# Cached index keys: the ReLU of every odd group on VectorE, between the rounds of the prompt's selection

### What does this kernel compute?

```python
def indexer_select(q_i, w_i, k_i_all, q_pos, n_sel):
    rel = jax.nn.relu(jnp.einsum('bqhd,bsd->bqhs', q_i, k_i_all))
    score = jnp.einsum('bqh,bqhs->bqs', w_i, rel).astype(jnp.float32)
    key_pos = jnp.arange(k_i_all.shape[1], dtype=jnp.int32)
    score = jnp.where(key_pos[None, None, :] <= q_pos[None, :, None], score, -jnp.inf)
    _, idx = lax.top_k(score, n_sel)
    valid = idx <= q_pos[None, :, None]
    return idx, valid
```

### Which lines change?

ScalarE does the ReLU of the even groups and of the last, short one (G = 16) alone. The ReLU of an odd group G is a `tensor_scalar` with a maximum against 0 on VectorE, from bank 7 into `relu2`. VectorE's program has it at fixed places: behind round m of token tile t, by the table `relu_after`, for example behind (3, 8) for group 15. The ReLUs of odd groups count on a semaphore of their own, and TensorE's waits in `products` and `row_product` go by the semaphore of the group's parity. All other lines are as before.

```diff
@@ -256,7 +256,7 @@
         ws_ready = sem("ws_ready"); ws_zero = sem("ws_zero"); ws_tr = sem("ws_tr"); wsel_ready = sem("wsel_ready"); qs_ready = sem("qs_ready")
         pidx_ready = sem("pidx_ready"); kx_in = [sem(f"kx_in{i}") for i in range(NKX)]
         kx_tr = sem("kx_tr"); kt_ev = sem("kt_ev"); kq_mm = sem("kq_mm")
-        sc_relu = sem("sc_relu"); sc_row = sem("sc_row"); sc_out = sem("sc_out"); bm_ready = sem("bm_ready")
+        sc_relu = sem("even_groups_relu"); sc_relu2 = sem("odd_groups_relu"); sc_row = sem("sc_row"); sc_out = sem("sc_out"); bm_ready = sem("bm_ready")
         kv_tr = sem("kv_tr"); kv_ev = sem("kv_ev"); qb_ready = sem("qb_ready")
         al_mm = sem("al_mm"); al_bias = sem("al_bias"); al_max = sem("al_max"); al_exp = sem("al_exp")
         p_ready = sem("p_ready"); at_tr = sem("at_tr"); at_ev = sem("at_ev"); av_mm = sem("av_mm"); av_mix = sem("av_mix")
@@ -685,7 +685,7 @@
                 if G >= 2:
                     act.wait_ge(sc_row, G - 1)
                 w = T if G < 16 else 2
-                nc.scalar.activation((wiT, relu2)[G % 2][:, 0:w], bank[6 + G % 2][:, 0:w], ACT.Relu).then_inc(sc_relu, 1)
+                nc.scalar.activation(wiT[:, 0:w], bank[6][:, 0:w], ACT.Relu).then_inc(sc_relu, 1)
 
             for u in range(4):
                 keys_out(u)
@@ -693,7 +693,8 @@
                 for u in range(4 * G + 4, 4 * G + 7):
                     if u < 64:
                         keys_out(u)
-                relu_group(G)
+                if G % 2 == 0:
+                    relu_group(G)
                 if G < 15:
                     keys_out(4 * G + 7)
             relu_group(16)
@@ -1155,11 +1156,21 @@
                 e = bm[:, SEG[t] + P * t:SEG[t] + P * t + P]
                 link(v_.tensor_tensor(e, e, ctri[:, :], ALU.add))
 
+            def relu_odd(G):
+
+                dve.wait_ge(kq_mm, G + 1)
+                if G >= 2:
+                    dve.wait_ge(sc_row, G - 1)
+                v_.tensor_scalar(relu2[:, :], bank[7][:, :], 0.0, None, ALU.max).then_inc(sc_relu2, 1)
+
+            relu_after = {(1, 4): 1, (1, 11): 3, (2, 1): 5, (2, 6): 7, (2, 11): 9, (3, 0): 11, (3, 4): 13, (3, 8): 15}
             for t in range(1, QT):
                 r = bm[:, SEG[t]:SEG[t] + P * (t + 1)]
-                for _ in range(SELP // 8):
+                for m in range(SELP // 8):
                     link(v_.max(top8[:, :], r))
                     link(v_.match_replace(r, top8[:, :], r, TAKEN))
+                    if (t, m) in relu_after:
+                        relu_odd(relu_after[t, m])
                 link(v_.tensor_scalar(r, r, TAKEN / 2, NEG, ALU.is_gt, ALU.mult))
             v_.tensor_copy(bm[:, SEG[0]:SEG[0] + P], ctri[:, :]).then_inc(bm_ready, 1)
 
@@ -1690,7 +1701,7 @@
 
                 pe.wait_ge(kt_ev, 4 * G + 4)
                 if G >= 2:
-                    pe.wait_ge(sc_relu, G - 1)
+                    pe.wait_ge((sc_relu, sc_relu2)[G % 2], G // 2)
                 for j in range(4):
                     last = mm(bank[6 + G % 2][32 * j:32 * j + 32, :], qs[:, 4 * (G // 2 % 2) + j, :], kT[:, (4 * G + j) % 8, :],
                               start=True, stop=True, tile_position=(0, 32 * j))
@@ -1699,7 +1710,7 @@
             def row_product(G):
 
                 s, g, half = G // 4, G // 2 % 2, G % 2
-                pe.wait_ge(sc_relu, G + 1)
+                pe.wait_ge((sc_relu, sc_relu2)[G % 2], G // 2 + 1)
                 if G < 2:
                     pe.wait_ge(si_acc, i)
                 mm(bank[half][32 * half:32 * half + NS * SEC, :], wsel[:, g, NS * SEC * s:NS * SEC * s + NS * SEC],
@@ -1722,14 +1733,14 @@
             row_product(14)
             row_product(15)
 
-            pe.wait_ge(sc_relu, 15)
+            pe.wait_ge(sc_relu, 8)
             for g in range(2):
                 for j in range(4):
                     b = 4 * g + j
                     last = mm(bank[6][32 * j:32 * j + 32, g:g + 1], qs[:, b, :], kiT[:, T + b:T + b + 1],
                               start=True, stop=True, tile_position=(0, 32 * j))
             last.then_inc(kq_mm, 1)
-            pe.wait_ge(sc_relu, 17)
+            pe.wait_ge(sc_relu, 9)
             for g in range(2):
                 last = mm(bank[2][0:NS * SEC, 0:1], wsel[:, g, NS * SEC * 3:NS * SEC * 4], wiT[:, g:g + 1],
                           start=(g == 0), stop=(g == 1))
```

### Where does the old version spend its time?

The page is one execution under the profiler, slowest core; times in us unless marked ns, Lnnn a source line. Parts: engine busy times, 40 slices in busy tenths (PEclk is TensorE's granted clock), DMA queues, the critical chain, the costliest instruction groups (busy, mean ns, idle before and its releaser), DMA issues.

```text
span 1205.6 us, 21917 instructions
## 1 busy us (share of the span) xinstructions
PE 1172.8 (97%) x9159; PEld 1111.0 (92%) x9159; DVE 622.9 (52%) x1178; ACT 448.6 (37%) x790; POOL 572.1 (47%) x276
## 2 busy tenths in 40 slices
PE   7999999999999999999999999799999999999995
PEld 6999995558999999999999999799999999999995
DVE  6500006999988975999997225343442534010014
ACT  5323225773224333433333324243524253232322
POOL 2354645331343333333536477856666375546451
PEclk9999999999999999999999999899999999999998
DMA  8234346470232222233342335345353525432213
GB/s 283 71 114 135 108 136 229 145 257 16 92 122 89 71 72 72 75 89 84 88 108 71 108 97 151 79 128 157 102 152 92 142 72 209 132 101 79 95 35 142
DMA packets 153399, 138.64 MB, mean 115 GB/s; under 512 B 4709, under 2 KB 145365, under 8 KB 151893
## 3 DMA queue, kind: packets, MB, share of 16 engines
q1 hardware_dynamic: 145222, 110.98, 30.8%
q0 software_dynamic: 6976, 22.03, 5.5%
q10 hardware_dynamic: 1120, 4.46, 1.0%
HBM read 127.08 MB, written 10.34 MB: 114 GB/s over the span
## 4 chain that ended last, share of the span: by engine, by line
PE 92%; DVE 3%; issue 2%; ACT 1%; DMA 1%; POOL 1%; another core or an unknown queue 0%; DVEq 0%; ACTq 0%
PE bank L1529 25%; PE bank L1530 25%; PE bank L1534 25%; PE bank L1551 6%; PE bank L1665 3%; PE bank L1784 1%; PE bank L1766 1%; PE bank L1695 1%; PE bank L1705 1%; PE bank L1615 0%; PE bank L1941 0%; PE bank L1936 0%; PE bank L1808 0%; DMA XT<-in_x_prompt 0%; PE bank L1600 0%
## 5 line engine op out<-in xcount | busy, mean ns | idle before, releaser
L1529 PE MATMUL bank<-Hh,Wh 128*128 128x264 f32 (+2 forms) x2432 | 632.8, 293 | 0.0
L1530 PE MATMUL bank<-Hl,Wh 128*128 128x264 f32 (+2 forms) x2432 | 624.4, 290 | 0.0
L880 POOL TENSOR_TENSOR Wl<-Wraw,Wh 128x2048 fp32r<-128x2048 f32 x84 | 386.7, 4604 | 471.1 <-ACT Wh L515 469.2
L1529 PEld LDWEIGHTS bank<-Hh,Wh 128*128 128x128 f32 x2432 | 459.1, 189 | 4.8 <-issue 3.8
L1530 PEld LDWEIGHTS bank<-Hl,Wh 128*128 128x128 f32 x2432 | 459.1, 189 | 2.3 <-issue 1.9
L1534 PE MATMUL bank<-Hh,Wl 128*128 128x264 f32 (+2 forms) x2432 | 356.5, 289 | 1.9 <-issue 1.9
L1534 PEld LDWEIGHTS bank<-Hh,Wl 128*128 128x128 f32 x2432 | 324.6, 188 | 0.9 <-issue 0.9
L515 ACT ACTIVATE Wh<-Wraw 128x2048 fp32r<-128x2048 f32 x84 | 160.4, 1911 | 359.1 <-PE bank L1534 358.9
L1462 DVE TENSOR_TENSOR Y<-Y,bank 128x512 f32 (+1 forms) x16 | 10.4, 685 | 159.9 <-PE bank L1551 159.9
L1131 DVE COPY QS<-mix 128x128 f32<-128x128 f32 x1 | 0.3, 279 | 138.2 <-ACT mix L521 138.2
L932 POOL DMA_INDIRECT kx<-in_cache_kidx,pidx x32 | 30.2, 943 | 38.4 <-PE bank L1551 32.2
(11 more groups left out here) (280 smaller groups left out, 1228.9 us busy)
## 6 DMA issues: line engine op xcount, KB each, us to landing
Wraw<-in_w_in SPq DMA_DIRECT2D x36, 1024.0 KB
Wraw<-in_w_in SPq DMA_DIRECT2D x64, 512.0 KB
Wraw<-in_w_out SPq DMA_DIRECT2D x16, 1024.0 KB
XT<-in_x_prompt ACTq DMA_DIRECT2D x4, 1024.0 KB, 8.7
sp__103<-in_state_ret SPq DMA_DIRECT2D x8, 512.0 KB, 4.1
out<-sp__103 SPq DMA_DIRECT2D x8, 512.0 KB, 5.0
Y<-in_x_prompt SPq DMA_DIRECT2D x1, 4096.0 KB
out<-Y SPq DMA_DIRECT2D x2, 1024.0 KB
```

The source lines that it names most:

```text
L880: nc.gpsimd.tensor_tensor(Wl[:, a, :, :], Wraw[:, a, :, :], Wh[:, a, :, :].bitcast(F32), ALU.subtract).then_inc(w_lo, 1)
L1529: mm(bank[i][:, 0:w], wh, Hh[:, kk, s], start=(a == 0 and k == 0), stop=False)
L1530: mm(bank[i][:, 0:w], wh, Hl[:, kk, s], start=False, stop=False)
```

### How long did it take before?

| | |
|---|---|
| time, median of 3 runs | 1198.52 us |
| the profiled execution's span | 1205.6 us |
| TensorE (PE) busy | 1172.8 us, 97% |
| VectorE (DVE) busy | 622.9 us, 52% |
| ScalarE (ACT) busy | 448.6 us, 37% |
| GpSimd (POOL) busy | 572.1 us, 47% |
| chain that ended last | PE 92%, DVE 3%, issue 2%, ACT 1% |

### What happened to the run time?

The edit cost 0.58% of the run time.

| | before | after |
|---|---|---|
| time, median | 1198.51 us (1198.41 to 1201.44, 4 runs) | 1206.30 us (1205.42 to 1206.93, 4 runs) |
| ratio, 95% interval | | 1.0058 (1.0046 to 1.0070) |
| profiled execution's span (its time) | 1205.6 us | 1203.8 us (1205.67 us) |

The changed kernel is slower by 0.6%, 7 to 8 us. The two spans say the opposite, because the profiled execution of before was an unusual one: from 758 us on ScalarE stood 11 us before one small copy, and TensorE stood 4.3 us of this time in one piece.

A forecast was written before the change was run, and what follows sets the result against it. TensorE was taken to set the pace in this stage, with VectorE's serial selection fixing the last ReLU's end. The time before plus TensorE's longer wait, 1198.5 + 2.4, gave 1200.9 us, range 1198.8 to 1202.8.

The forecast's parts named there:

- The last ReLU comes late, and VectorE's program fixes when: Behind round (3, 8): group 15's ReLU ends at 280.7 instead of 278.33 us, so TensorE stands 2.4 us longer.
- The first seven ReLUs come before the row products that need them, and TensorE doesn't wait for them: Between selection rounds: seven ReLUs end in time, the sixth and seventh with some half a microsecond to spare; no TensorE wait.
- The clock was put at nothing: Behind the last row product: the forecast had no term for the clock; the dense chunk was to keep TensorE full.
- ScalarE's relief, at most some 2 us of TensorE's gaps: Indexer's stage: taking eight ReLUs (4.8 us) off ScalarE can shorten only TensorE's gaps, some 2 us in all.
- 0.65 us for one ReLU on VectorE: Between selection rounds: each ReLU lengthens VectorE's serial run by 0.65 us, estimated between 0.60 and 0.69 us.
- The rival of 1 us a ReLU: VectorE: last ReLU ends 2.8 us later still, delaying the prompt's attention; about 1204 us; chance 0.14 for slower by over 0.3%.
- VectorE's delay of 5.2 us: Ahead of the first logits: eight ReLUs of 0.65 us delay VectorE, but 5.12 us of idle time there should absorb it.

### Why was the prediction wrong?

The change moves the ReLU of every odd group of cached keys from ScalarE to fixed places in VectorE's run of selection rounds. Foretold were 1200.9 us, 2.4 us more than before; measured were 1206.3. The main cause of the loss is that these ReLUs end too late for TensorE, the last one above all. The stage is taken from the last weight conversion ahead of the indexer to the first one behind it. In the changed kernel it is 107.64 us long; in a second, undisturbed trace of the kernel before it is 101.97 us, 5.67 us less. The row product of the last odd group (15), which needs the last of these ReLUs, starts 92.64 us from the start of the stage instead of 88.38, 4.26 us later, and a lower clock behind it takes the other 1.4 us. With the same eight ReLUs on VectorE, but six of them one to three rounds earlier, the stage was 102.14 us long, and no difference of the time from before was shown (ratio 1.0006, 0.9994 to 1.0019).

Point by point:

- **The last ReLU comes late, and VectorE's program fixes when: the mechanism was right, the size wrong.** Foretold was that TensorE stands 2.4 us longer in all, whatever it gained before; the row product came 4.26 us later. The sum took the old end of this ReLU on ScalarE, 278.33 us, from a trace in which TensorE was late itself. From the start of the stage that is 278.33 - 187.24 = 91.09 us; in the undisturbed trace it is 273.21 - 184.88 = 88.33, 2.8 us earlier. The new end on VectorE was foretold 0.8 us too late (280.7 - 187.24 = 93.4 against 279.29 - 186.70 = 92.6). That the idle time in front of the row product then measured 2.44 us is a coincidence: TensorE had already spent 1.7 us of the 4.26 in earlier waits. With this ReLU two rounds earlier the time fell from about 1206 to 1201.9 us. With only this one late and the other seven early, the row product started at 92.65 us and the time was 1206.9 us.
- **The first seven ReLUs come before the row products that need them, and TensorE doesn't wait for them: this step failed.** TensorE waited 1.7 us for groups 5 to 13. The margins, half a microsecond for groups 11 and 13, were read from the trace in which TensorE had lost 2.2 us between the first and the last product of the stage (51.04 against 48.81 us). In the undisturbed run TensorE comes earlier, and the row product of group 11, at 77.67 us from the start of the stage, had to move to 79.30 us. In the changed kernel these waits are hidden behind the last one: without them TensorE waited 4.13 us there instead of 2.44. With the last ReLU two rounds earlier they show, and the stage was 1.84 us longer than before.
- **The clock was put at nothing.** Behind the idle wait of 2.44 us the granted clock fell to half (1.2 GHz): the matmuls were 0.22 us apart from 281.50 to 283.9 us, then 0.12. From the first dense matmul behind the stage to the next conversion it took 13.23 us instead of 11.91, so this costs 1.3 us. With TensorE kept at work by 24 transposes in the wait, the clock stayed at 1.00 and the stage was 1.21 us shorter. The Trainium skill, in "TensorE: Matmul & The Clock Gate", section "What's actually happening", has the same two levels, 1.2 and 2.4 GHz, with the lower one after idle time; the trace agrees, with 0.22 us against 0.12 us a matmul.
- **ScalarE's relief, at most some 2 us of TensorE's gaps: nothing came.** The gaps were a disturbance of that one trace: TensorE was busy 15.00 of 15.00 us from 240 to 255 in the other. With the ReLUs well placed the stage is 0.17 us longer than before, not shorter.
- **0.65 us for one ReLU on VectorE: near.** It lasts 0.69 us and the next maximum starts 0.61 us after it. The rival of 1 us a ReLU, with about 1204 us in sum, came closer to the time but isn't what happened. The Trainium skill, in "VectorE: DVE Perf Modes", section "Why PSUM operands drop a tier", states that an fp32 operation that reads PSUM runs at VectorE's base rate; 0.69 us from PSUM against 0.49 us for the scaling of 512 columns in SBUF (line 1257 of the changed kernel) agrees.
- **VectorE's delay of 5.2 us costs nothing behind the stage: right, but not because it meets 5.12 us of idle time at the first logits.** In the undisturbed trace of before that idle time is 2.92 us. After the change it is 3.77 us, because the logits themselves come 5.7 us later. Where only VectorE was late (the ReLUs well placed), the idle time was gone and the logits started 2.2 us later, and the next 470 us were still no longer. The lag of the changed kernel stays at 7.49 us from 294 us on and is 7.44 us at 761 us.

The stage accounts for 5.7 us of a difference of 7.2 to 7.8 us between the medians. As a ratio it is 1.0047, and that lies within the intervals of both comparisons of the changed kernel with before (1.0046 to 1.0070 and 1.0032 to 1.0065). So the rest can be chance. In both traces of the changed kernel the clock fell near 775 us, behind a wait of TensorE for GpSimd that before has too (2.7 us in each); this costs 1.5 us, and the undisturbed execution of before was spared it. Of the four traced kernels with these ReLUs at other places or with TensorE kept at work, two were spared it and two were not. Whether the change makes this fall more frequent no run separates from chance.

### What carries over to other kernels?

Work that another engine waits for, put at fixed places into a serial run, makes that run set the consumer's pace: place it by the consumer's undisturbed pace, and rather early. Here six ReLUs one to three rounds earlier left VectorE idle for 0.5 us in all, and the late places cost the consumer 5.7 us. Before margins of half a microsecond are read from a trace, compare its span with the timed runs; here the span was 7 us above the median, and one more trace would have shown a TensorE that arrives earlier. A wait of TensorE that matches the forecast is no proof of the forecast: the start of the same work, counted from the same point, has to be compared too, since an earlier wait shortens a later one. The wait of 2.44 us, on a TensorE that was full, cost its length and 1.3 us more for the fallen clock behind it.

### What did the runs show of the hardware?

The clock's fall depends on more than the wait. The same 2.7 us of idle time near 775 us left the clock at 1.00 in the execution of 1196.73 us and at 0.89 (15 us stretch) in that of 1205.67 us. A wait of 4.13 us in place of 2.44 brought the clock of a 12 us stretch to 0.60 in place of 0.86. In both kernels the last ReLU ended 92.6 us from the start of the stage, yet the one with the longer wait had a stage 2.3 us longer (109.90 against 107.64 us).

The times of one unchanged kernel go with the clock too: before ranged from 1196.29 to 1201.10 us over 28 runs beside the experiments. The mean granted clock was 0.995 in the five runs of 1196.3 to 1196.8 us and 0.992 in the two of 1201.0 and 1201.1. Its traced execution of 1196.73 us had no fall near 20 us or near 775 us.
